# Half of the prompt attention moved behind the first expert gathers of a hybrid decoder step

### What is the reference?

```python
h = x + merge_branches(pool_y, mla_o, mem_o, gates, lp)   # sigmoid gates, then @ w_o
y = h + peer_ffn(rmsnorm(h), lp)

# mla_prompt_attention, one tile of 128 queries at a time, i = 0..3
L = 128 * i + 128
s = q_nope @ k_nope[:L] + q_rope @ k_rope[:L]             # causal mask, scale
o = softmax(s) @ v[:L]

# peer_ffn: idx and gate from the top 16 of 16 x 16 candidates of each of 8 heads
a = gelu(einsum('cd,ckd->ck', hc, peer_u[idx]))
y = einsum('ck,ckd->cd', gate * a, peer_v[idx])
```

### What was edited?

The attention units of prompt tiles 2 and 3 (counted from 0) leave the stage before `part(0)` and become background units, released at the ticks 8, 10, 12 and so on; the ticks of `part(1)` move back. Arrays that hold all columns (`xnT`, `pyT`, `moT`, `xoT`, `qxT`, `qT`) become pairs, one for each part, so that places in memory come free apart. The weights of `part(1)` get a place of their own, in memory that the attention's arrays hold until it is done. The ring takes its places from a table: 11 at the start, 14 from place 120 of the order, 18 from place 400; each gather takes the place that is reckoned to be free first. The late units add the causal mask on TensorE, through a matrix product with the identity, in place of VectorE's addition.

```diff
-RING = 14
+SLOT_AT = [(37, 0, None), (159, 0, None), (195.5, 0, None), (163, 3, 12), (167, 3, 12), (171, 5, 14), (175, 5, 14),
+           (179, 7, 16), (183, 7, 16), (20, 9, 16), (24, 9, 16)]
+SLOT_AT += [(150, 120, "att"), (154, 120, "att"), (199.5, 120, "att")]
+SLOT_AT += [(115.75 + 4 * i, 400, 32) for i in range(4)]
+RING = len(SLOT_AT)
...
+def assign_slots():
+
+    ready, last, uses = [0] * RING, [None] * RING, [0] * RING
+    slot_of, turn_of, before = [], [], []
+    for s, (kind, n, e) in enumerate(ORDER):
+        i = min((k for k in range(RING) if SLOT_AT[k][1] <= s), key=lambda k: (ready[k], k))
+        slot_of.append(i)
+        turn_of.append(uses[i])
+        before.append(last[i])
+        ready[i] = s + 8 if kind == "u" else PLACE["v", n, e | 3] + 10
+        last[i], uses[i] = s, uses[i] + 1
+    return slot_of, turn_of, before
...
 def background_ticks():
 
-    ticks = [24 + 3 * h for h in range(2 * MERGE)]
-    ticks += [172 + 4 * r for r in range(12)]
-    ticks += [222 + 3 * t for t in range(3)]
-    ticks += [234 + 4 * t for t in range(3)]
-    ticks += [252 + 7 * j for j in range(QJ + 2)]
+    ticks = [8 + 2 * i for i in range(ATT_TICKS)]
+    ticks += [84 + 27 * h // 10 for h in range(2 * MERGE)]
+    ticks += [215 + 32 * r // 10 for r in range(12)]
+    ticks += [256 + 3 * t for t in range(3)]
+    ticks += [267 + 4 * t for t in range(3)]
+    ticks += [282 + 6 * j for j in range(QJ + 2)]
     return ticks
...
             def load_merge(g, m):
...
                 else:
-                    sp.wait_ge(pq_mm, (14, 16)[m])
+                    sp.wait_ge(at_mm, len(ATT))
+                    sp.wait_ge(at_pv, len(ATT))
...
             for s, (kind, n, e) in enumerate(ORDER):
                 if s == 0:
                     pool.wait_ge(stored, 16 * 3)
-                if s >= RING:
-                    was, pn, pe = ORDER[s - RING]
+                gate = SLOT_AT[SLOT[s]][2] if BEFORE[s] is None else None
+                if gate == "att":
+                    pool.wait_ge(at_pv, len(ATT))
+                    pool.wait_ge(at_tm, len(ATT))
+                    pool.wait_ge(at_xm, len(GROUPS))
+                elif gate is not None:
+                    pool.wait_ge(pq_mm, gate)
+                if BEFORE[s] is not None:
+                    was, pn, pe = ORDER[BEFORE[s]]
...
+            def late_scores(u):
+                kind, q, h, L = ATT[u]
+                b = 4 + u % 2
+                if u >= FRONT + 2:
+                    pe.wait_ge(at_exp, u - 1)
+                if kind == "mla":
+                    pe.matmul(bank[:, b, 0:L], tile_of(qT, q + 1)[0:QD, h], kT[0:QD, h, 0:L], start=True, stop=False)
+                    pe.matmul(bank[:, b, L - P:L], eye, mask, start=False, stop=True).then_inc(at_mm, 1)
+                else:
+                    pe.matmul(bank[:, b, 0:L], tile_of(qxT, q + 1)[:, h], mkT[:, h], start=True, stop=True).then_inc(at_mm, 1)
...
+            def late_exp(u):
+                kind, _, _, L = ATT[u]
+                act.wait_ge(at_max, u + 1)
+                act.wait_ge(at_tm, u - 2)
+                act.activation(prb[:, u % 3, 0:L], bank[:, 4 + u % 2, 0:L], ACT.Exp,
+                               scale=MLA_SCALE if kind == "mla" else MEM_SCALE, bias=nmax[:, u:u + 1],
+                               accum_out=rsum[:, u:u + 1]).then_inc(at_exp, 1)
...
+            def late_max(u):
+                kind, _, _, L = ATT[u]
+                dve.wait_ge(at_mm, u + 1)
+                link(dve.reduce_max(nmax0[:, u:u + 1], bank[:, 4 + u % 2, 0:L], AX_X))
+                ts(nmax[:, u:u + 1], nmax0[:, u:u + 1], -(MLA_SCALE if kind == "mla" else MEM_SCALE), None,
+                   ALU.mult).then_inc(at_max, 1)
...
-            bg = Background(part(1))
+            bg = Background(in_turn(late_heads(), part(1)))
```

More of the change, by code:

```diff
@@ L1 @@
 from contextlib import ExitStack
+from itertools import chain as in_turn
 import concourse.bass as bass
@@ L55, in cols, with tile_of @@
     return slice(SEQ, NT) if t == 0 else slice((t - 1) * P, t * P)
-def slot(t):
-    return (t - 1) % TILES
+def tile_of(pair, t):
+    first, second = pair
+    if t == 0:
+        return second[:, :, 2 * P:2 * P + NS]
+    return (first if t < 3 else second)[:, :, (t - 1) % 2 * P:(t - 1) % 2 * P + P]
 STREAM = [("qkv", 0, 256), ("qkv", 256, 256), ("qkv", 512, 160),
@@ L87 @@
 LAST_U = max(n for n, u in enumerate(UNITS) if u[1] == "u")
-ATT = [("mla", q, h, P * (q + 1)) for q in range(4) for h in range(H)]
-ATT += [("mem", q, h, MEM) for q in range(4) for h in range(XH)]
+ATT = [("mla", q, h, P * (q + 1)) for q in range(2) for h in range(H)]
+ATT += [("mem", q, h, MEM) for q in range(2) for h in range(XH)]
+FRONT = len(ATT)
+ATT += [("mla", q, h, P * (q + 1)) for q in range(2, 4) for h in range(H)]
+ATT += [("mem", q, h, MEM) for q in range(2, 4) for h in range(XH)]
 def gather_order():
@@ L109, with att_groups, late_attention @@
 LAG = 4
-def background_ticks():
-    ticks = [24 + 3 * h for h in range(2 * MERGE)]
-    ticks += [172 + 4 * r for r in range(12)]
-    ticks += [222 + 3 * t for t in range(3)]
-    ticks += [234 + 4 * t for t in range(3)]
-    ticks += [252 + 7 * j for j in range(QJ + 2)]
+def att_groups():
+    out = []
+    for n, (kind, q, h, _) in enumerate(ATT):
+        if h == 0:
+            out.append([kind, q, n, n])
+        out[-1][3] = n
+    return out
+GROUPS = att_groups()
+GROUP_OF = {n: g for g, (_, _, a, b) in enumerate(GROUPS) for n in range(a, b + 1)}
+FRONT_GROUPS = GROUP_OF[FRONT]
+def late_attention():
+    start, tick = {}, 0
+    for g in range(FRONT_GROUPS, len(GROUPS)):
+        for u in range(GROUPS[g][2], GROUPS[g][3] + 1):
+            start[u] = tick
+            tick += 1
+        tick += 2
+    return start, tick + 4
+START_OF, ATT_TICKS = late_attention()
+UNIT_AT = {tick: u for u, tick in START_OF.items()}
+LAST_OF = {START_OF[GROUPS[g][3]]: g for g in range(FRONT_GROUPS, len(GROUPS))}
+def background_ticks():
+    ticks = [8 + 2 * i for i in range(ATT_TICKS)]
[4 more added lines that the diff above has]
+    ticks += [282 + 6 * j for j in range(QJ + 2)]
     return ticks
@@ L245, in hybrid_step, with pair @@
         unew = at(19.25, [PG, NS])
[L247 to L252, removed]
+        def pair(first, second, n):
+            return at(first, [n, 2 * P]), at(second, [n, 2 * P + NS])
+        xnT = pair(20, 28, DK)
+        pyT = pair(37, 41, 4)
+        moT = pair(45.5, 53.5, 4)
+        xoT = pair(49.5, 58, 4)
+        qxT = pair(62.5, 66.5, 4)
+        qT = pair(71, 79, H)
+        mask = at(4.75, [P])
         cT = at(88, [2, NT])
@@ L312, in hybrid_step @@
         otm = at(154, [2, 512])
[L314 to L323, removed]
+        WHERE = (163, 115.75)
+        wmg = [at(kb, [2, 12, 2 * P]) for kb in WHERE]
+        wo = [at(kb, [3, DK, 256]) for kb in WHERE]
+        wpq = [at(kb, [3, DK, 2 * P]) for kb in WHERE]
+        mgT = [at(105, [DK, 256]), at(140, [DK, 288])]
+        sig = at(92, [2, 288])
+        qp = at(203.5, [2, 288])
+        hall_b = at(53.5, [2, D])
+        hall = [at(62.5, [D]), at(71, [D]), hall_b[:, 0], hall_b[:, 1], at(41, [D])]
+        hn = [at(kb, [D]) for kb in (75, 88, 66.5, 75, 88)]
         hnT = xnT
-        sc_a, sc_b = at(78.5, [2, QJ, NKEY]), at(49, [QJ, NKEY])
-        sc_s = at(105, [4, NKEY])
-        scores = [sc_a[:, 0], sc_a[:, 1], sc_b, sc_a[:, 0]]
+        sc = [at(kb, [QJ, NKEY]) for kb in (45.5, 105, 79)]
+        sc_s = at(113, [4, NKEY])
+        scores = [sc[0], sc[1], sc[2], sc[0]]
         keysT = at(94.5, [2, P])
@@ L330, in hybrid_step @@
         fold = ident[:, 1, 0:NS]
-        head_parts = hn_a[:, 0]
-        zw = at(119, [2, QW, NS])
-        ring = [at(127 + 4 * i, [D]) for i in range(9)] + [at(187 + 4 * i, [D]) for i in range(RING - 9)]
+        head_parts = at(75, [D])
+        zw = at(187, [2, QW, NS])
+        ring = [at(kb, [D]) for kb, _, _ in SLOT_AT]
         h_dot = bank[:, 2:4].rearrange("p a b -> p (a b)")
@@ L566, in load_queries @@
                     sp.wait_ge(pq_mm, QJ * g + 2 * jj - 4)
-                sp.dma_start(wpq[:, (jj + 1) % 3], wq[:, :, jj]).then_inc(ld_pq[jj % 3], 16)
+                sp.dma_start(wpq[g][:, (jj + 1) % 3], wq[:, :, jj]).then_inc(ld_pq[jj % 3], 16)
             for m in range(2):
                 load_merge(0, m)
-            sp.wait_ge(at_mm, len(ATT))
-            sp.wait_ge(at_pv, len(ATT))
-            sp.wait_ge(at_xm, len(GROUPS))
+            sp.wait_ge(at_mm, FRONT)
+            sp.wait_ge(at_pv, FRONT)
+            sp.wait_ge(at_xm, FRONT_GROUPS)
             sp.wait_ge(st_lat, 16 * 4)
             load_merge(0, 2)
-            sp.dma_start(hall_a[:], x_prompt[0, 0:2 * P].rearrange("(t p) d -> p t d", p=P)).then_inc(ld_hall, 16)
+            for p in range(2):
+                sp.dma_start(hall[p], x_prompt[0, p * P:(p + 1) * P]).then_inc(ld_hall, 16)
             sp.dma_start(keys[:, 0], peer_k1[0]).then_inc(ld_keys, 16)
@@ L703, in stream @@
```

(125 more changed lines are left out.)

79 lines of the change are left out of this document (36 added, 43 removed).

### What does the profiler show before the change?

How to read it: one execution, slowest core, us unless ns; L and a number is a source line. 1 busy time by engine, 2 the same in 40 slices (tenths; PEclk the granted TensorE clock), 3 DMA queues, 4 the chain that set the end, 5 groups by cost and what they waited for, 6 DMA issues and landing times.

```text
span 2215.8 us, 22237 instructions
## 1 busy us (share of the span) xinstructions
PE 1360.5 (61%) x6926; PEld 795.6 (36%) x6926; DVE 1196.3 (54%) x2874; ACT 406.1 (18%) x1229; POOL 1107.6 (50%) x1225
## 2 busy tenths in 40 slices
PE   7997777999987678877477633333333333333344
PEld 5885544778876445544144300000000000000011
DVE  2104324521128986556775766866866766866511
ACT  2213222530012220201122111011011011111000
POOL 0003520000005555556666777777777777777774
PEclk9998989899998889888688865556555656566568
DMA  7213652125439999999999999999999999999997
GB/s 213 77 63 104 167 162 89 46 67 164 146 111 369 363 352 395 396 395 367 393 401 399 404 401 401 405 407 406 406 404 405 406 396 401 409 395 409 396 410 310
DMA packets 269164, 687.35 MB, mean 310 GB/s; under 512 B 36039, under 2 KB 119912, under 8 KB 269039
## 3 DMA queue, kind: packets, MB, share of 16 engines
q0 software_dynamic: 161792, 579.94, 66.9%
q1 hardware_dynamic: 107255, 106.00, 15.0%
HBM read 681.84 MB, written 4.18 MB: 310 GB/s over the span
## 4 chain that ended last, share of the span: by engine, by line
DMA 34%; PE 31%; DVE 11%; POOL 9%; issue 7%; SPq 5%; DVEq 2%; ACT 1%; POOLq 0%; ACTq 0%
PE bank L676 20%; DMA arena<-in_peer_v_dram,arena 14%; DMA arena<-in_peer_u_dram,arena 14%; POOL arena L641 9%; PE bank L1152 7%; DVE arena L1904 6%; DVEq L1813 2%; PE bank L672 2%; SPq L512 1%; SPq L516 1%; SPq L513 1%; DMA arena<-in_x_sample_dram 1%; DMA arena<-in_w_pool_out_dram 1%; DMA arena<-in_w_x_out_dram 1%; DMA arena<-in_w_mla_out_dram 1%
## 5 line engine op out<-in xcount | busy, mean ns | idle before, releaser
L1152 PE MATMUL bank<-arena 128*32 128x512 f32 x2176 | 438.7, 948 | 716.1 <-DMA arena<-in_peer_v_dram,arena 716.0
L1904 DVE CUSTOM_DVE_ANT_0 arena<-arena,bank 128x1024 f32<-128x1024 f32 x544 | 654.0, 1220 | 355.8 <-DMA arena<-in_peer_u_dram,arena 340.8
L641 POOL DMA_INDIRECT arena<-in_peer_u_dram,arena x544 | 520.4, 957 | 580.6 <-DVE arena L1850 362.6
L676 PE MATMUL bank<-arena 128*128 128x256 f32 (+7 forms) x2940 | 710.3, 400 | 63.3 <-DVE arena L1782 23.7
L641 POOL DMA_INDIRECT arena<-in_peer_v_dram,arena x544 | 517.0, 950 | 272.5 <-PE bank L1152 138.6
L676 PEld LDWEIGHTS bank<-arena 128*128 128x128 f32 (+2 forms) x2940 | 546.6, 195 | 237.3 <-issue 81.5
L1152 PEld LDWEIGHTS bank<-arena 128*32 128x32 f32 x2176 | 87.7, 147 | 1033.6 <-issue 1033.2
L1186 ACT ACTIVATE arena<-bank 128x256 f32<-128x256 f32 (+12 forms) x322 | 125.5, 419 | 461.4 <-PE bank L1139 158.8
L672 PE MATMUL bank<-arena 128*128 128x128 f32 (+4 forms) x766 | 120.7, 306 | 58.8 <-DMA arena<-in_cache_k_rope_dram 17.5
L633 POOL DMA_DIRECT2D arena<-in_cache_kv_latent_dram x64 | 34.5, 539 | 227.8 <-issue 227.8
L672 PEld LDWEIGHTS bank<-arena 128*128 128x128 f32 (+4 forms) x766 | 101.5, 159 | 93.6 <-issue 47.8
(11 more groups left out here) (158 smaller groups left out, 832.6 us busy)
## 6 DMA issues: line engine op xcount, KB each, us to landing
arena<-in_w_in_dram SPq DMA_DIRECT2D x30, 1024.0 KB, 7.0
arena<-in_w_peer_q_dram SPq DMA_DIRECT2D x16, 1024.0 KB, 15.7
arena<-in_peer_u_dram,arena POOLq DMA_INDIRECT x544, 6.7
arena<-in_peer_v_dram,arena POOLq DMA_INDIRECT x544, 6.5
arena<-in_cache_kv_latent_dram POOLq DMA_DIRECT2D x64, 128.0 KB, 2.4
arena<-in_cache_kv_latent_dram SPq DMA_DIRECT2D x64, 128.0 KB, 2.2
arena<-in_w_o_dram SPq DMA_DIRECT2D x8, 1024.0 KB, 10.5
arena<-in_cache_mem_k_dram SPq DMA_DIRECT2D x8, 512.0 KB, 4.2
```

The costliest lines, as they stand in the source:

```text
L641: pool.indirect_dma_start(out=ring[s % RING], out_offset=None, in_=table[0], in_offset=IndirectOffsetOnAxis(ap=ix, axis=0)).then_inc(land[ ...
L676: last = pe.matmul(dst, lhs(k), rhs(k), start=(k == 0), stop=(k == n - 1))
L1152: last = pe.matmul(bank[32 * j:32 * j + 32, c], zw[:, n % 2, QW // 4 * j + m], ring[at_slot[j] % RING][:, c * 512:(c + 1) * 512], start=(f ...
L1904: dve.tensor_tensor_reduce(ring[s % RING], ring[s % RING], h_dot, 1.0, 0.0, ALU.mult, ALU.add, act_a[:, n % 2, k:k + 1]).then_inc(u_free, 1)
```

### How fast was the old version?

| | before |
|---|---|
| median time | 2219.64 us |
| the profiled execution, its own time | 2217.5 us |
| its span in the profile | 2215.8 us |
| TensorE, VectorE, ScalarE, GpSimd busy | 61%, 54%, 18%, 50% |
| gathers (software queue) | 579.94 MB, 66.9% of the engines' span |
| HBM traffic over the span | 310 GB/s |
| product of one gather (L1904, VectorE) | x544, 1220 ns |
| issue of one gather (L641, GpSimd) | x544, 957 ns and x544, 950 ns |

### Did it help?

Run time went up by 1.2%.

| | before | after |
|---|---|---|
| median time | 2219.67 us | 2244.07 us (2242.15 to 2244.73, 4 runs) |
| ratio to before | 1 | 1.0117, 95% interval 1.0105 to 1.0129 |
| span in the profile | 2215.8 us | 2242.4 us |

The account below looks back on a forecast made before the run. The prediction took the kernel as bound by the gather stream: its start, plus bytes at about 400 GB/s, plus queue idling. 2219.6 - 45 + 15 + 19 + 5 - 4 gave about 2210 us, range 2188 to 2232.

Parts of the forecast that it names:

- The gain: Start of the gathers: with the attention of the last two tiles moved behind it, everything after moves up by 45 us.
- VectorE sets the pace of the first 64 gathers: Start of the gather stream: the first 64 gathers, all peer_u, each need a VectorE product; VectorE is busy 112 of 120 us.
- What the late units give back: First gathers' stretch: 24 row maxima, scalings and four normalisations add about 20 us, some 6 us merge work leaves: plus 15 us.
- merge work that leaves the stretch: VectorE during the first gathers: some 6 us of second-merge work goes elsewhere, taken off the late units' 20 us.
- The late weights: Second merge, from tick 84, not 24: about five 1.5 MB weight loads come after the first gathers' stretch, plus 19 us.
- the places: Gather ring and second merge: 11 places, not 14, and tighter merge ticks cost perhaps 5 us more.
- The 18 places later: Last 700 gathers: 18 places in the ring may return 4 us.
- The way to the other side: VectorE waits in order for paced engines, first 64 products take 20 us longer, blocked weighing drains places: 2232 us; slower 0.27.

### Why was the prediction wrong?

The forecast was 2210 us, a small gain; the kernel took 2244.07 us, 24.4 us more than before. The main cause: the start of the gathers, 45.7 us earlier, fell into a stretch that the queues do not set, and three costs that came with it, each more than 20 us, ate it. Few open places at the start cost 21 us (that part alone made the kernel before 2239.15 us in place of 2218.03 us). The later second merge cost 25 us (alone: 2243.23 us). The late units, the attention units of the last two tiles, cost 23.5 us (without them the changed kernel took 2220.68 us). 21 + 25 + 23.5 - 45.7 is +23.8 us; 24.4 us were measured. That they meet this closely is partly luck: the intervals of the three costs are some 4 to 6 us either way, two were measured in the kernel before and one in the changed kernel, and the 18 places are not in the sum. Undone one after the other in the changed kernel, the costs bear it out: 2220.7 us without the late units, 2194.0 us with the merge early again besides, 2170.4 us with six places at the start and 14 from place 20 besides.

- The gain, said to be 45 us: right. The first product comes at 632.7 us in place of 678.4 us, and the kernel with all three costs undone ends 49 us before the kernel before.
- VectorE sets the pace of the first 64 gathers, each of which needs a product there: right. It is busy 111 of 120 us between 680 and 800 us, and taking 17.0 us of maxima and scalings off it shortened the kernel by 13 to 15.5 us. The Trainium skill, "Perfetto Trace Analysis", section "Optimization Strategy", says that a kernel can have regimes with different most-contended engines, and interleaving them may help. The trace agrees: in the changed kernel without the late units the queues carried 312 GB/s in the 140 us after 660 us, and 357 GB/s with the merge interleaved there.
- What the late units give back, said to be 15 us, was 23.5 us. Their 20 us on VectorE were sized rightly (17.0 us of maxima and scalings, and four normalisations at 0.69 us with their reciprocals); the mistake was to take off 6 us for merge work that leaves the stretch. What its leaving does is part of the later merge, which as a whole lost 25 us. The 8 us or so beyond the maxima are normalisations, the waits and the other engines' share; the runs do not split them.
- The late weights, said to be 19 us for 7.5 MB behind the stretch, were undersized: 25 us in the kernel before and 26.7 us in the changed one, each with the tighter ticks. The mechanism was at most half the story. In the kernel before only 4.5 MB of weights left the first stretch, and about 8 us of the loss fell there; about 17 us fell behind, between 800 and 1120 us, where merge and weighing meet on TensorE (a reading of the trace that no run isolates). The prediction counted bytes and forgot that TensorE stood idle in the first stretch, too: with the later merge alone it was busy 47 us of 140 us in place of 101 us.
- The step that failed most is the places: "tighter merge ticks and 11 places, not 14, cost perhaps 5 us more". Few places cost 21 us. The 11 places were not the main point: only three of them are open until the expert queries of the first two tiles are through (GpSimd's waits for them were 27.3 us in the changed kernel). In that time VectorE, which is to set the pace, starves. When the kernel before was given this table alone, VectorE was busy 16.0 us of 40 us in place of 36.6 us, and the end came 21 us later. The diff says so in its table (0, 3, 5, 7 and 9 as first uses, 12 to 16 as gates); the prediction read the totals of the table and not its gates.
- The 18 places later, said to return 4 us: the stream did become faster (409 in place of 406 GB/s), but no run isolates what that gave.

The way to the other side that the prediction named, VectorE waiting in order, was there. One wait of 16.0 us stood ahead of the second merge, whose weights had come late, and ended at 840 us. Between 800 and 1120 us VectorE waited a further 63.4 us for TensorE ahead of the gate products of the merge, in the kernel before 6.5 us. This way was put at 2232 us, with the three places at the start left out.

### What carries over to other kernels?

An earlier start of a stream is worth what the stream can use: look at what sets the pace right behind the new start, here VectorE and three places of memory, not at what sets it on average. Work that fills idle queues and an idle TensorE is not overhead: moving it behind the idle stretch cost 25 us here, and it may then stand in front of something in order. When buffers open by a schedule, read the count open at each moment, with the event that opens the next, against latency and pace of the consumer.

### What did the runs show of the hardware?

More gathers in flight raised the time of one far more than the rate of all. First the kernel before, then after, with 14 and 18 places: a steady stretch, and, over the whole run, the median time from issue to landing of a gather of 512 KB (last number, us):

```profile
1400.00:1600.00 200.00, 70.91 (x316) 13.41 (x312) 146.01 (x346) 23.92 (x78) 146.90 (x154) 0.58 1.02 406
...
arena<-in_peer_u_dram,arena POOLq DMA_INDIRECT x544, 6.7
```

```profile
1400.00:1600.00 200.00, 70.33 (x316) 13.18 (x308) 140.56 (x333) 30.49 (x109) 148.80 (x156) 0.59 1.03 409
...
arena<-in_peer_u_dram,arena POOLq DMA_INDIRECT x544, 15.4
```

Landing goes from 6.7 to 15.4 us, the rate from 406 to 409 GB/s: at 14 places, with a DMA share of 1.02, the engines were all but full. That gathers issued by GpSimd and weights issued by SyncE run on the same 16 engines and interleave is also what the Trainium skill says in "DMA: Bandwidth & Descriptors", section "Issuing engines are not separate DMA queues"; the trace agrees: in the changed kernel's merge, from 950 to 1000 us, the two together moved 395 GB/s (15.85 MB of gathers, 3.88 MB of weights), no more than the 409 GB/s of the gathers' own stretch.

TensorE's granted clock was 0.51 between 660 and 800 us in the kernel without late units, where it was busy 7 of 140 us, and 0.54 to 0.71 in the changed kernel between 680 and 800 us, where it worked in short pieces; just before, in `part(0)`, it was 1.00. That is the lower of its two levels, 1.2 GHz, for much of the late units. A score product of 512 columns took 872 ns there, in the attention of the kernel before 617 ns on average. What this cost the kernel was not measured.
